# The gated tile ahead of the weight subtraction in the output steps of a feed-forward part

### What does this kernel compute?

```python
def swiglu(h, w_in, w_out):
    g, u = jnp.split(h @ w_in, 2, axis=-1)
    return (jax.nn.silu(g) * u) @ w_out

def adaln(cond, prm):
    mod = jax.nn.silu(cond) @ prm["mod_w"] + prm["mod_b"]
    return jnp.split(mod, N_MOD, axis=-1)
...
def half_ffn(x, m, name):
    sh, sc, g = m
    h = modulate(rms_norm_2(x, prm[name + "_norm"]), sh, sc)
    return x + 0.5 * g * swiglu(h, prm[name + "_w_in"], prm[name + "_w_out"])
```

### What was edited?

In the output steps, the loop over `i` from 2 * KH, VectorE's call of `hidden` (the gated tile that falls due in this step) stands ahead of `split_weights` (the subtraction for the piece of this step) instead of behind it. Only i = 22 and i = 24 have a gated tile; in the other six steps `hidden` returns at once. The input steps, the other engines and the semaphores stay as they are.

```diff
                     for i in range(2 * KH, PIECES):
+                        hidden(half, i - LAG)
                         split_weights(nm, half, i)
-                        hidden(half, i - LAG)
                         if i - 2 * KH >= LAG:
                             add(half, i - 2 * KH - LAG)
                         modulations(steps[PIECES * half + i])
```

### What did one profiled run look like?

One profiled execution on the slowest core, in us unless ns is written; L12 is line 12 of the kernel. 1 busy time (PEld: TensorE's weight loads), 2 busy tenths in 40 slices (PEclk: granted clock), 3 DMA queues, 4 the chain that ended last, 5 costly groups with the idle time before them and its releaser, 6 DMA issues.

```text
span 2545.0 us, 38159 instructions
## 1 busy us (share of the span) xinstructions
PE 2424.2 (95%) x15684; PEld 2071.6 (81%) x15684; DVE 1662.8 (65%) x2598; ACT 990.8 (39%) x1493; POOL 50.4 (2%) x72
## 2 busy tenths in 40 slices
PE   8999999999989899899989989989999999998999
PEld 7999999998977788776457778877888887967999
DVE  5779867698677657644864766665765564365654
ACT  5347544466542122252464221223421224456432
POOL 0000000000000000000030000000000000021000
PEclk9999999999989999999999999999999999999999
DMA  6644345544534443423102444343333332402553
GB/s 248 240 150 135 133 155 200 194 153 141 169 114 149 157 165 149 157 83 105 67 1 100 149 161 161 149 161 145 132 151 144 132 131 105 150 34 100 166 190 108
DMA packets 66717, 358.71 MB, mean 141 GB/s; under 512 B 15472, under 2 KB 20720, under 8 KB 30192
## 3 DMA queue, kind: packets, MB, share of 16 engines
q1 hardware_dynamic: 66544, 356.27, 38.8%
HBM read 351.82 MB, written 1.05 MB: 139 GB/s over the span
## 4 chain that ended last, share of the span: by engine, by line
PE 67%; DVE 16%; DMA 7%; ACT 5%; issue 4%; POOL 1%; SPq 1%; DVEq 0%; ACTq 0%; POOLq 0%
PE psum L1234 10%; PE psum L1235 10%; PE psum L1236 10%; PE psum L810 7%; PE psum L847 6%; PE psum L849 6%; PE psum L848 6%; DMA wring<-in_w_b_ffn_in 5%; DVE products L2211 5%; DVE w_lo L2342 2%; DVE slab L2332 2%; ACT w_hi L1743 2%; PE psum L925 1%; PE psum L931 1%; PE psum L926 1%
## 5 line engine op out<-in xcount | busy, mean ns | idle before, releaser
L1743 ACT ACTIVATE w_hi<-wring 128x1024 fp32r<-128x1024 f32 (+1 forms) x240 | 269.4, 1142 | 733.9 <-DMA wring<-in_w_b_ffn_in 345.2
L2342 DVE TENSOR_TENSOR w_lo<-wring,w_hi 128x1024 fp32r<-128x1024 f32 (+1 forms) x240 | 318.8, 1329 | 346.2 <-ACT w_hi L1743 345.8
L1234 PE MATMUL psum<-h_hi,w_hi 128*128 128x512 f32 (+1 forms) x1280 | 466.6, 365 | 17.0 <-DVE w_lo L2342 17.0
L1235 PE MATMUL psum<-h_lo,w_hi 128*128 128x512 f32 (+1 forms) x1280 | 465.7, 364 | 0.0
L1236 PE MATMUL psum<-h_hi,w_lo 128*128 128x512 f32 (+1 forms) x1280 | 465.5, 364 | 0.0
L2211 DVE CUSTOM_DVE_ANT_0 products<-wring,cond,prm 128x1024 bf16<-128x1024 f32 x288 | 369.3, 1282 | 6.9
L847 PE MATMUL psum<-h_hi,w_hi 128*128 128x256 f32 (+1 forms) x1176 | 354.7, 302 | 8.1 <-DVE ring_lo L2184 7.7
L849 PE MATMUL psum<-h_hi,ring_lo 128*128 128x256 f32 (+1 forms) x1176 | 349.8, 297 | 0.0
L848 PE MATMUL psum<-h_lo,w_hi 128*128 128x256 f32 (+1 forms) x1176 | 349.1, 297 | 0.0
L2184 DVE TENSOR_TENSOR ring_lo<-wring,w_hi 128x1024 fp32r<-128x1024 f32 x208 | 247.5, 1225 | 133.9 <-ACT w_hi L1649 131.4
L1234 PE MATMUL psum<-hidden_hi,w_hi 128*128 128x512 f32 (+1 forms) x704 | 260.3, 370 | 32.2 <-DVE hidden_lo L2362 32.2
(11 more groups left out here) (211 smaller groups left out, 3428.7 us busy)
## 6 DMA issues: line engine op xcount, KB each, us to landing
wring<-in_w_b_ffn_in SPq DMA_DIRECT2D x80, 1024.0 KB, 5.0
wring<-in_w_mod SPq DMA_DIRECT2D x72, 1024.0 KB, 7.0
wring<-in_w_b_ffn_out SPq DMA_DIRECT2D x64, 704.0 KB, 4.9
wring<-in_w_b_merge SPq DMA_DIRECT2D x24, 1024.0 KB, 4.9
wring<-in_w_b_out SPq DMA_DIRECT2D x16, 1024.0 KB, 4.8
wring<-in_w_b_in SPq DMA_DIRECT2D x16, 1024.0 KB, 5.9
wring<-in_w_b_q SPq DMA_DIRECT2D x12, 1024.0 KB, 5.1
wring<-in_w_b_k SPq DMA_DIRECT2D x12, 1024.0 KB, 5.1
```

The costliest lines, as they stand in the source:

```text
L1234: nc.tensor.matmul(acc, wh[:, k, :], rhs_hi[k], start=(k == 0), stop=False)
L1235: nc.tensor.matmul(acc, wh[:, k, :], rhs_lo[k], start=False, stop=False)
L1743: A(part_piece(w_hi, q, i), raw_piece(c, i), ACT.Copy).then_inc(weights_rounded, 1)
L2342: V.tensor_tensor(part_piece(w_lo, q, i), raw_piece(c, i), part_piece(w_hi, q, i).bitcast(F32), ALU.subtract).then_inc(weights_split, 1)
```

### How fast was the old version?

| What | Value |
|---|---|
| time, median of 3 executions | 2541.45 us (2539.26 to 2545.79) |
| the profiled execution: its own time, its span | 2546.74 us, 2545.0 us |
| TensorE matmuls busy | 2424.2 us, 95% of the span |
| VectorE busy | 1662.8 us, 65% |
| ScalarE busy | 990.8 us, 39% |
| DMA: moved, mean rate | 358.71 MB, 141 GB/s |
| chain that ended last, by engine | PE 67%, DVE 16%, DMA 7%, ACT 5% |
| granted TensorE clock, mean | 0.975 |

### Faster or slower?

The kernel now needs 1.1% less time.

| | before | after |
|---|---|---|
| median of 4 executions | 2540.97 us (2539.26 to 2545.79) | 2514.16 us (2511.7 to 2519.05) |
| the profiled execution: its own time, its span | 2546.74, 2545.0 us | 2514.28, 2512.5 us |
| granted TensorE clock, mean | 0.975 | 0.982 |

The ratio of after to before is 0.9894, with a 95% interval of 0.9874 to 0.9914: the kernel became 26.8 us (1.1%) faster by the medians. The two profiled executions differ by more, 32.5 us, because the one of before lies 5.8 us above its median.

The account below looks back on a forecast made before the run. TensorE should set the pace where the change acts, with the weights the limit afterwards. Gains of 5.4 + 8.1 = 13.5 us in each of two feed-forward parts make 27 us: 2514.5 us predicted, range 2508 to 2525.

Parts of the forecast that it names:

- The wait is removed: Output steps: tile ahead of VectorE's DMA-bound subtraction; TensorE loses about 1 us instead of 8.07, earlier ring releases remove that too.
- Each wait removed is worth its 8.1 us to TensorE's output pieces: Output pieces: four waits of about 8.1 us for a gated tile's low part, 32.2 us in all, go.
- The first half's gain is only partly kept, since the weights become the limit: Start of the second half: VectorE follows TensorE by about 1.75 + 3.6 = 5.4 us, not 8.
- a second half keeps its gain: Second half of a feed-forward part: the whole 8.1 us is kept, as the adds behind it wait for TensorE.
- The two other feed-forward parts do not change: Only two feed-forward parts show the wait; the other two were expected unchanged.
- The sum, 27 us: Whole kernel: 5.4 + 8.1 = 13.5 us for each of the two parts that show the wait, 27 us.
- The way to the other side: Sixteen subtractions come 1.8 us later, TensorE waits for each: 16 x 1.8 = 29 us, so 2570 us; slower had chance 0.02.

### Why was the prediction right, and which of its terms were mis-sized?

The kernel became 26.8 us faster (2540.97 to 2514.16 us) because the last gated tile of a half no longer stands, in VectorE's program order, behind a weight subtraction that waits for a DMA. TensorE had waited for that tile four times, 32.2 us in all, and after the change it does not wait for it at all. With only this tile moved the kernel took 2519.44 us, which is 21.8 us of the gain; with only the other tile moved, 2535.59 us, and the four waits were still there with 22.5 us; with the tile put 2.5 us later than before, 2551.46 us, 10.2 us slower than before.

That the subtraction waits for a DMA, and that VectorE itself sets this DMA off, can be read from the trace of before. The DMA queue waits for VectorE's modulation products, as their weights share the ring of four slots (730 to 1800 us: total us, times, longest us). It issued the loads of the next output weights at 844.61, when VectorE's last product had just ended (844.58); ScalarE waited for them and rounded from 848.68 on, and VectorE subtracted from 850.09 on:

```profile
SPq L730 <- DVE mods L2211: 688.5, 48, 19.7
```

```profile
844.61 0.80 SPq L730 DMA_DIRECT2D wring<-in_w_b_ffn_out  x2
...
848.68 1.38 ACT L1743 ACTIVATE w_hi<-wring 128x1408 fp32r<-128x1408 f32 x1 [12.02 <-DMA wring<-in_w_b_ffn_out]
```

VectorE was idle for these 5.5 us, and the tile of 1.87 us fits into them. A half of a feed-forward part, in what follows, is 22 input pieces of weights, which give 11 gated tiles, and then 8 output pieces, which multiply these tiles; the two feed-forward parts that show the wait have four such halves.

Point by point:

- *The wait is removed.* Right. The tile was to begin when the last modulation product ends (844.58 before), about 1 us too late for TensorE, and the earlier release of the ring was to take that last 1 us away. It begins at 840.30, right behind that product: 4.3 us earlier, of which 2.4 us are an earlier start of the whole part in this execution. The other 1.9 us come from the tile before it, which also moved into idle time and no longer stands between a subtraction and these products. TensorE goes on without a gap. With only the last tile moved, waits of 0.88 and 0.76 us stayed in the two first halves, which bears out both the 1 us and what removes it.
- *Each wait removed is worth its 8.1 us to TensorE's output pieces.* This term was too small. The output pieces of the four halves became 11.2, 10.7, 10.9 and 9.5 us shorter. The missing 3 us in a first half are TensorE's clock. Windows of the kernel before, around one wait of 8.07 us that ends at 853.56 (us, busy us and instructions by engine, granted clock, DMA share, GB/s):

```profile
845.00:854.00 9.00, 0.93 (x4) 0.51 (x3) 3.84 (x5) 2.75 (x2) 0.00 (x0) 0.75 0.72 277
854.00:862.00 8.00, 8.00 (x24) 6.22 (x24) 7.00 (x11) 0.00 (x0) 0.00 (x0) 0.64 0.01 2
862.00:870.00 8.00, 8.00 (x37) 6.63 (x36) 3.31 (x4) 2.77 (x2) 0.00 (x0) 1.00 0.79 311
```

  After the wait TensorE is busy for the whole of 854 to 862 us, but makes 24 matmuls instead of 37, at a granted clock of 0.64: most of this stretch is at 1.2 GHz, and in the next one TensorE is back at 2.4 GHz. Thirteen matmuls at 8.00 / 37 = 0.216 us are 2.8 us, which nearly fills the gap between 8.07 and 11.2. The same place in the kernel after, with no wait:

```profile
844.00:852.00 8.00, 8.00 (x37) 6.61 (x36) 6.05 (x7) 2.77 (x2) 0.00 (x0) 1.00 0.52 212
852.00:860.00 8.00, 8.00 (x37) 6.63 (x36) 3.08 (x5) 0.69 (x1) 0.00 (x0) 1.00 0.46 165
```

  The clock stays at 1.00. Over all four stretches of output pieces the granted clock rose from 0.93 to 0.95 up to 1.00, and TensorE's busy time fell from 253.4 to 243.3 us for the same work: 32.2 us of waits and 10.1 us of busy time make up the whole 42.3 us. The forecast had left the second term out. The Trainium skill, TensorE: Matmul & The Clock Gate, Part 1: The HAM clock gate, has the low rate as the default state, which activity releases; the trace agrees, with 0.64 behind the wait and 1.00 where TensorE did not pause. By that rule a wait that stops TensorE can cost more than its length.
- *The first half's gain is only partly kept, since the weights become the limit.* Right in kind, too small in size: 2.7 us were to be given back in each part that shows the wait, as VectorE would follow TensorE by 5.4 us and not by 8.1, and 4.8 and 7.4 us were, so that 6.5 and 3.6 us passed on where 5.4 were expected. Of the 4.8 us, 2.8 us are longer waits for subtracted weights (4.1 us from 820 to 1110 us, where before there was one of 1.4), and the low clock behind the longest of them, shown below, accounts for most of the rest. Of the 7.4 us, 4.9 are such waits, where before there was none. With the change in the first halves alone the kernel gained 7.6 us, far from the 22 us that two such halves gain when nothing is given back. That a second half keeps its gain was right: from its last matmul to the first of the next part it took 303.8 us before and 301.6 us after.
- *The two other feed-forward parts do not change.* Right: from the start of the third to the end of the span 773.8 us before and 775.8 after.
- *The sum, 27 us.* It met the 26.8 us measured, but with two errors that partly cancel: the output pieces of the four halves gained 42.3 us where 32.4 were expected, and the input pieces of the two second halves gave back 12.1 us where 5.4 were expected. In the two profiles that leaves 30.2 us. That the sum came this close is partly luck.
- *The way to the other side,* sixteen subtractions coming later and TensorE waiting for each, did not happen: in the output pieces behind the moved tile there is no wait for weights. The waits for weights grew by 7.2 us over the whole execution (17.0 to 24.2), and the longest of those in a second half comes from TensorE arriving earlier, not from a later subtraction: the piece that it holds up starts at 988.08 instead of 998.18, 10.1 us earlier, but TensorE was ready for it 11.6 us earlier.

### What carries over to other kernels?

In an engine that runs in program order, look at what stands right behind an instruction that waits for a DMA: if it is already able to run and another engine needs it, it belongs ahead of that wait, and it then fills idle time. When summing the gain, add the low clock that the trace shows behind a wait of TensorE that goes, and take off what the next limit (here the ring of weights) gives back before the following stage; the waits that remain in the trace of before do not show the second, because the removed wait was hiding it.

### What did the runs show of the hardware that was not expected?

A much shorter wait can cost clock too. In the kernel after, TensorE waits 2.84 us for weights until 988.08, and the granted clock in the stretch that follows is 0.81, with 29 matmuls instead of 37:

```profile
980.00:988.00 8.00, 5.24 (x24) 4.00 (x22) 1.89 (x4) 2.38 (x3) 0.00 (x0) 0.98 0.81 304
988.00:996.00 8.00, 7.92 (x29) 6.49 (x30) 7.89 (x12) 2.71 (x4) 0.00 (x0) 0.81 0.22 92
996.00:1004.00 8.00, 8.00 (x37) 6.64 (x36) 6.29 (x10) 0.41 (x1) 0.00 (x0) 1.00 0.52 188
```

Eight matmuls of 0.216 us are 1.7 us, more than half of the wait itself. The wait of 0.88 us that was left when only the last tile was moved cost no clock. Windows of that run:

```profile
844.00:852.00 8.00, 7.59 (x33) 6.30 (x34) 4.30 (x5) 2.76 (x2) 0.00 (x0) 1.00 0.76 304
852.00:860.00 8.00, 8.00 (x37) 6.61 (x36) 5.18 (x9) 0.00 (x0) 0.00 (x0) 1.00 0.19 63
```

So cutting the wait from 8.07 us to 0.88 took away the loss of clock behind it as well, which helps that run come so near to the whole change. The length of a wait alone does not tell what it costs: in the kernel before, a wait of 1.99 us that ends at 805.80 was followed by a clock of 1.00 (806 to 814 us), while with the change made in the first halves alone a wait of 1.84 us that ends at 1640.64 was followed by 0.79 (1640 to 1648 us). What makes the difference was not tested.
